# Order of the high and low matmuls inside a wide tile of split-fp32 weights

## The diff under test

In a wide tile the 16 matmuls of 512 columns and the 16 of 256 columns no longer stand in two trains; they alternate, in the order high 0, low 0, low 1, high 1, low 2, high 2, and so on, so the last one of a tile is a high one. The wait for `hi_ready` ahead of the tile is gone, and the wait for `lo_ready` stands ahead of the whole tile. `wide_first`, which works on two tiles in step while x arrives in four parts, gets the same order within each part and tile, so that the low matmuls of one tile no longer follow the high ones of both.

```diff
-            def wide_high(q, s, o, ks):
-
-                for k in ks:
+            def wide(o, w_hi, w_lo, k, first, last):
+
+                both = x_pair[:, k].rearrange("p h t -> p (h t)")
+                if first:
+                    pe.matmul(o, w_hi, both, start=True, stop=False)
+                    pe.matmul(o[:, 0:T], w_lo, xhi[:, k, :], start=False, stop=False)
+                    return None
+                pe.matmul(o[:, 0:T], w_lo, xhi[:, k, :], start=False, stop=False)
+                return pe.matmul(o, w_hi, both, start=False, stop=last)
+
+            def wide_tile(q, s, bank, n_used):
+
+                chunk(q, s)
+                for k in range(DT):
                     c = slice(k * P, k * P + P)
-                    ins = pe.matmul(o, whi[:, s, c], x_pair[:, k].rearrange("p h t -> p (h t)"), start=k == 0, stop=False)
-                return ins
-
-            def wide_low(q, s, o, ks):
-
-                for k in ks:
-                    c = slice(k * P, k * P + P)
-                    ins = pe.matmul(o[:, 0:T], wlo[:, s, c], xhi[:, k, :], start=False, stop=k == DT - 1)
-                return ins
-
-            def wide_tile(q, s, bank, n_used):
-
-
-                pe.wait_ge(hi_ready, q * SLOTS + (s + 1))
-                wide_high(q, s, ps[:, bank, :], range(DT))
-                chunk(q, s)
-                wide_low(q, s, ps[:, bank, :], range(DT)).then_inc(chunk_used, n_used)
+                    ins = wide(ps[:, bank, :], whi[:, s, c], wlo[:, s, c], k, k == 0, k == DT - 1)
+                ins.then_inc(chunk_used, n_used)
 
             def wide_block(q, summed_, tables=None):
 
@@ -1993,13 +1989,12 @@
                 banks = FIRST_BANKS[name]
                 for p in range(4):
                     pe.wait_ge(norm_lo, LO0[name] + p + 1)
-                    ks = range(4 * p, 4 * p + 4)
                     for s in (0, 2):
                         if p == 0:
                             chunk(q, s)
-                        wide_high(q, s, ps[:, banks[s], :], ks)
-                    for s in (0, 2):
-                        ins = wide_low(q, s, ps[:, banks[s], :], ks)
+                        for k in range(4 * p, 4 * p + 4):
+                            c = slice(k * P, k * P + P)
+                            ins = wide(ps[:, banks[s], :], whi[:, s, c], wlo[:, s, c], k, k == 0, k == DT - 1)
                         if p == 3 and s == 0:
                             ins.then_inc(chunk_used, 1)
                 wide_tile(q, 1, banks[1], 2)
```

## What the kernel has to compute

```python
def sqrelu_mlp(x, w_up, w_down):
    h = jax.nn.relu(x @ w_up)          # 2048 -> 8192, twice
    return (h * h) @ w_down

def dilated_attention(x, w_qkv, w_out):
    B, S, D = x.shape
    qkv = (x @ w_qkv).reshape(B, S, 3, N_ATTN_GROUPS, N_SLOTS, HEAD_DIM)
    ...

def _conv_ffn(h, w_up, conv_w, conv_b, w_down):
    a = h @ w_up                       # 2048 -> 2 x 5632
    ...
    gate, val = jnp.split(a, 2, axis=-1)
    return (jax.nn.silu(gate) * val) @ w_down
```

## The kernel as it stood

| | before |
|---|---|
| time, median of 3 runs (us) | 3286.61 (3284.87 to 3292.3) |
| the profiled execution's own time (us) | 3284.87 |
| its span (us), mean granted TensorE clock | 3283.1, 0.992 |
| PE busy | 3205.0 us, 98% |
| PEld (weight loads) busy | 2808.7 us, 86% |
| DVE / ACT busy | 2137.8 us, 65% / 1443.3 us, 44% |
| chain that ended last, by engine | PE 94%, DVE 3%, ACT 2% |
| chain, share of L1961 (high) / L1968 (low) | 29% / 15% |
| PE at L1961 waited for DVE `wlo` | 2.8 us in 3 waits |
| PE at L1944 waited for DVE `wlo` | 17.9 us in 3 waits |
| DMA, mean rate over the span | 187 GB/s |

### Its profile

One profiled execution on the slowest core, in us unless ns is written; L12 is line 12 of the kernel. 1 busy time (PEld: TensorE's weight loads), 2 busy tenths in 40 slices (PEclk: granted clock), 3 DMA queues, 4 the chain that ended last, 5 costly groups with the idle time before them and its releaser, 6 DMA issues.

```text
span 3283.1 us, 45413 instructions
## 1 busy us (share of the span) xinstructions
PE 3205.0 (98%) x17728; PEld 2808.7 (86%) x17728; DVE 2137.8 (65%) x1926; ACT 1443.3 (44%) x1245; POOL 392.6 (12%) x543
## 2 busy tenths in 40 slices
PE   7999999999999999999999999979999999999998
PEld 7878888888889999978888888869887888888887
DVE  7757656666665555567666666677657777676767
ACT  4444444444453333344444444344654544444443
POOL 2202333444351000000000000005000000000000
PEclk9999999999999999999999999989999999999999
DMA  7545555556554544446555555545334555555553
GB/s 273 186 178 213 201 209 201 202 200 208 203 181 173 188 169 174 173 170 243 190 190 189 189 189 191 191 144 189 123 124 165 199 198 189 188 188 192 192 192 115
DMA packets 117675, 613.13 MB, mean 187 GB/s; under 512 B 13456, under 2 KB 44240, under 8 KB 50256
## 3 DMA queue, kind: packets, MB, share of 16 engines
q1 hardware_dynamic: 94640, 594.72, 50.7%
q10 hardware_dynamic: 22944, 17.10, 1.6%
HBM read 599.20 MB, written 12.58 MB: 186 GB/s over the span
## 4 chain that ended last, share of the span: by engine, by line
PE 94%; DVE 3%; ACT 2%; DMA 1%; issue 1%; SPq 0%; POOL 0%; DVEq 0%; ACTq 0%; POOLq 0%
PE ps L1961 29%; PE ps L1968 15%; PE ps L2043 11%; PE ps L2044 11%; PE ps L2045 11%; PE ps L1944 2%; PE ps L1945 2%; PE ps L1946 2%; PE ps L2204 1%; PE ps L2205 1%; PE ps L2206 1%; DVE wlo L1081 1%; DMA raw<-weights 1%; ACT whi L570 1%; PE ps L2124 0%
## 5 line engine op out<-in xcount | busy, mean ns | idle before, releaser
L570 ACT ACTIVATE whi<-raw 128x2048 fp32r<-128x2048 f32 (+3 forms) x572 | 1044.4, 1832 | 1559.9 <-PE ps L1968 891.8
L1081 DVE TENSOR_TENSOR wlo<-raw,whi 128x2048 fp32r<-128x2048 f32 (+3 forms) x572 | 1255.7, 2200 | 492.5 <-ACT whi L570 491.2
L1961 PE MATMUL ps<-x_pair,whi 128*128 128x512 f32 x4224 | 1013.7, 392 | 11.8 <-issue 9.0
L1961 PEld LDWEIGHTS ps<-x_pair,whi 128*128 128x128 f32 x4224 | 780.5, 189 | 166.2 <-issue 9.6
L1968 PEld LDWEIGHTS ps<-x_pair,wlo 128*128 128x128 f32 x4224 | 544.8, 192 | 21.4
L1968 PE MATMUL ps<-x_pair,wlo 128*128 128x256 f32 x4224 | 550.9, 283 | 0.0
L2043 PE MATMUL ps<-whi,hid_hi 128*128 128x512 f32 x1280 | 500.1, 391 | 0.1
L2044 PE MATMUL ps<-wlo,hid_hi 128*128 128x512 f32 x1280 | 498.6, 389 | 0.0
L2045 PE MATMUL ps<-whi,hid_lo 128*128 128x512 f32 x1280 | 498.2, 389 | 0.0
L1119 DVE TENSOR_TENSOR resid<-resid,ps 128x1024 f32<-128x1024 f32 x167 | 203.8, 1220 | 190.4 <-PE ps L2045 188.7
L2045 PEld LDWEIGHTS ps<-whi,hid_lo 128*128 128x128 f32 x1280 | 240.3, 188 | 50.6
(11 more groups left out here) (364 smaller groups left out, 3290.4 us busy)
## 6 DMA issues: line engine op xcount, KB each, us to landing
raw<-weights SPq DMA_DIRECT2D x515, 1024.0 KB, 4.8
raw<-weights SPq DMA_DIRECT2D x32, 768.0 KB, 4.2
read_tab<-read_tables SPq DMA_DIRECT2D x2, 3072.0 KB, 11.0
raw<-weights SPq DMA_DIRECT2D x8, 640.0 KB, 9.7
drive_tables<-drive_out ACTq DMA_DIRECT2D x16, 256.0 KB, 2.2
read_tables<-c_wide ACTq DMA_DIRECT2D x32, 128.0 KB, 2.0
drive_tab<-drive_tables SPq DMA_DIRECT2D x4, 1024.0 KB, 7.2
x_in<-x_t SPq DMA_DIRECT2D x4, 512.0 KB, 6.6
```

What stands on the lines that cost most here:

```text
L570: act.activation(whi[:, s, 0:width], raw[:, s, 0:width], ACT.Copy).then_inc(hi_ready, 1)
L1081: dve.tensor_tensor(wlo[:, s, 0:width], raw[:, s, 0:width], whi[:, s, 0:width].bitcast(F32), ALU.subtract).then_inc(lo_ready, 1)
L1961: ins = pe.matmul(o, whi[:, s, c], x_pair[:, k].rearrange("p h t -> p (h t)"), start=k == 0, stop=False)
```

## Expected

The prediction took TensorE, busy for 98% of the span, as the bound: 264 tiles x 5.57 us unchanged, waits plus 0 to 3 us, one wait fewer per tile worth under 1 us, giving 3287 us, range 3279 to 3300.

## On the chip

Slower: a run takes 0.57% more time than it did.

The kernel after took 3307.26 us (median, 3304.31 to 3307.79) against 3285.74 us for the kernel before in the same session: ratio 1.0057, 95% interval 1.0042 to 1.0072. It is slower by 0.6%, outside the range that was given. The ratio is an estimate over the recorded executions, of which the kernel after has eight (3301.10 us at a granted clock of 0.993 to 3310.06 us at 0.989), and not the quotient of the two medians, which is 1.0065.

A forecast was written before the change was run, and what follows sets the result against it.

The forecast's parts named there:

- no change: Whole kernel: time within 0.2% of before, forecast 3287 us, chance 0.77.
- a pair should stay at 0.348 us: Wide tiles: one 512-column matmul (0.228 us) plus one 256-column matmul (0.120 us) keep their time when alternated.
- slower: Whole kernel: slower by over 0.2%, chance 0.16.
- The argument from the loads: Wide tiles: a 192 ns load already hides behind short matmuls 0.120 us apart, so alternating should add nothing.
- The rival that the prediction named: Wide tiles: exposed loads ahead of long matmuls, up to 0.07 us per pair, about 300 us, 3585 us; no separate chance.
- The wait for the low weights: Start of wide tiles: low half ready 12.3 us ahead in feed-forward, 3.8 us in attention; waits add 0 to 3 us.
- The later end of a tile's last matmul: End of wide tiles: the final 512-column matmul drains about 0.1 us later, and the consumers have time for it.

## Review

### Why the prediction was wrong

The prediction said no change, 3287 us in a range of 3279 to 3300; measured were 3307.26 us against 3285.74, ratio 1.0057 (1.0042 to 1.0072).

**Main cause: the alternating order of long and short matmuls.** In a wide tile 16 matmuls of 512 columns (long) and 16 of 256 (short) stood in two trains, and now alternate. A 512-column matmul behind a 256-column one holds TensorE longer before the next start than one in a steady train: 236.0 ns against 226.7, of which the short one gives back 3.2 (116.8 against 120.0). With 15 such places in a tile instead of one, a tile grows from 5567 to 5647 ns. 264 tiles x 80 ns are 21.1 us; the profiled span grew by 19.8 us, as the waits within wide tiles shrank by 4.6 us and the matmuls outside them took 3.7 us more. With the old trains kept and only the wait moved, the kernel took 3285.83 us, no longer than before. With both matmuls 512 columns wide, alternating and trains gave the same tile, 7253 ns, which is 32 x 226.7 within 1 ns: the order costs only where widths differ. With the two kinds in trains of eight the tile took 5587 ns, in trains of four 5613 ns.

**The step that failed: "a pair should stay at 0.348 us".** The prediction took the mean distances in the two trains (0.228 and 0.120 us, together a tile of 5.57 us over 16) and carried them over to another order; a pair came to 0.353 us (5647 ns over 16). The mean already held a loss: 16 x (226.7 + 120.0) is 5547 ns, and the 20 ns above that come from the seam between the short train of one tile and the long train of the next. This can be read in the trace of the kernel before. Two groups of 16 long matmuls at L1961 have different lengths there: 3.82 us where short ones ran ahead (the group at 2733.16 us), 3.79 us where the 512-column matmuls of a down projection ran ahead (the group at 2788.35 us):

```profile
2733.16 3.82 PE L1961 MATMUL ps<-x_pair,whi 128*128 128x512 f32 x16
...
2788.12 0.39 PE L2045 MATMUL ps<-whi,hid_lo 128*128 128x512 f32 x1
2788.35 3.79 PE L1961 MATMUL ps<-x_pair,whi 128*128 128x512 f32 x16
```

A row of x16 that is 0.03 us longer in one neighbourhood than in the other is the price of the seam at the long ones (7 ns of it come back at the short ones), and it had to be multiplied by the new number of seams. Taken at its full 20 ns for 15 seams it would have given 264 x (15 - 1) x 20 ns = 74 us, too much, since with one long and one short in turn a seam costs 6.7 ns; but it would have put "slower" ahead of "no change".

**The argument from the loads was too coarse.** The prediction reasoned that a load hides behind a short matmul already, so that a short one ahead of a long one demands no more, and concluded that no distance changes. At the long matmul this missed by about ten nanoseconds, and ten nanoseconds, 4224 times, are 42 us. The rival that the prediction named had this direction, with an exposed load of up to 70 ns per pair; the loss is 5 ns per pair (80 ns over 16). Matmuls and weight loads (PEld) in the timeline of the kernel after:

```profile
2742.80 0.40 PE L1965 MATMUL ps<-x_pair,whi 128*128 128x512 f32 x1
2742.80 0.19 PEld L1964 LDWEIGHTS ps<-x_pair,wlo 128*128 128x128 f32 x1
2743.03 0.28 PE L1964 MATMUL ps<-x_pair,wlo 128*128 128x256 f32 x1
2743.03 0.19 PEld L1965 LDWEIGHTS ps<-x_pair,whi 128*128 128x128 f32 x1
2743.15 0.40 PE L1965 MATMUL ps<-x_pair,whi 128*128 128x512 f32 x1
```

The distance that has grown is the one from a long matmul to the short one behind it (2742.80 to 2743.03), and there the load of the short one has ended 0.04 us before the short one starts, so the short one isn't seen to wait for its load. The load of the long one is recorded until 2743.22, 0.07 us past the start of its matmul; in a steady train of short ones, whose loads are recorded with 192 ns, each overruns in the same way at 120.0 ns from start to start. Whether this overlap causes the loss isn't shown: no run here separates the load from other parts of the engine's pipe. Nor does the number of short ones ahead explain the loss by itself. A seam costs 6.7 ns net with single matmuls in turn, 16.5 with trains of four and 20 with trains of eight or sixteen, but in these kernels the long trains shrink with the short ones. The long matmuls of a down projection, which go on for longer, lose 9 ns behind singles in turn, 45 behind trains of four and 27 behind a train of eight or sixteen. What in the engine does this stays open.

The Trainium skill, "TensorE: Matmul & The Clock Gate", section "Wait — 56ns, not 53.3ns?", puts warm back-to-back matmuls at N / 2.4 GHz + about 2.5 ns, which as an estimate is 215.8 ns for 512 and 109.2 ns for 256 columns. The trace does not agree: it has 226.7 and 120.0 ns, about 11 ns more at either width, in fp32r with a weight load for each matmul, and at a granted clock of 1.00 of 2.4 GHz in this stretch (2733 to 2745 us). The measured distances decide.

**The wait for the low weights: right.** It was foreseen that asking for them at the start of the tile costs 0 to 3 us. With the wait alone moved and the trains kept, the kernel took 3285.83 us, ratio 0.9993 (0.9983 to 1.0004), and the wide tiles' wait for VectorE's low half fell from 2.8 to 0.9 us in the kernel after. The later end of a tile's last matmul did no harm that shows either: VectorE and ScalarE stayed at 65% and 44%.

**The half of the PSUM bank: no part.** With the short matmul added to the half of the bank on which the next long one does not begin, the tile stayed at 5647 ns and the span at 3302.6 us against 3302.9 (3301.62 us in the median, within the 3301.10 to 3310.06 of the kernel after).

### What to carry to other kernels

Where TensorE is busy throughout and matmuls of different widths share a stream, group them by width in long trains, and cross from short to long as seldom as the waits allow: here a tile took 5567, 5587, 5613 and 5647 ns with 1, 2, 4 and 15 crossings. Before reordering, compare groups of the same instruction in different neighbourhoods: a difference of some ns per seam, times thousands of seams, is the answer. Don't divide a stage by its instructions and take the mean into a new order.

### What was not expected of the hardware

- The first five 512-column matmuls behind a train of eight or more 256-column ones start 233.4, 235.7, 228.4, 232.5 and 230.8 ns apart, in the kernel before and in the kernel with trains of eight the same averages within a tenth of a nanosecond or two, and then 226.7: 27 ns in all. The first short one behind a long train is back in 113.3 ns instead of 120.0.
- Behind a tile of four long and four short in turn a long train takes 235, 234, 235, 225, 231, 235, 228, 232 and 231 ns before it is at 226.7: 45 ns in all, more than behind eight or sixteen short ones.
- With single matmuls in turn the long ones aren't alike: they repeat 232, 240 and 236 ns, with short ones of 118, 120 and 113 ns behind them. The 236.0 ns is their mean.
- Where all matmuls of the wide tiles had 512 columns they stayed 226.7 ns apart, whether high and low weights alternated or stood in trains.
- A train of long ones that starts behind a wait is slow at its start too: in the down projections of the kernel before, 234.5, 232.2 and 233.0 ns for the first three, as the mean of 30 places.
